# The last group's final norm with its weight multiplied first and its scaling on two engines, the weight in a load of its own, and new priorities for every stage

### Which function is being tuned?

```python
for l in range(DEPTH):                       # DEPTH = 1, D = 1024, D_FF = 3072
    h = rms_norm(x, norm1_g[l])
    proj = h @ w_in[l]                       # lru_x | lru_gate | q | k | v
    out_a = jax.nn.gelu(lru_gate, approximate=True) * lru_h      # gated linear recurrence
    out_b = diff_attention(q, k, v, rel_bias, lam, diff_subln_g[l], lambda_init)
    x = x + jnp.concatenate([out_a, out_b], axis=-1) @ w_out[l]
    h = rms_norm(x, norm2_g[l])
    gate, val = jnp.split(h @ ffn_w_up[l], 2, axis=-1)
    gate = causal_dwconv(gate, ffn_conv_w[l], ffn_conv_b[l])
    x = x + (jax.nn.gelu(gate, approximate=True) * val) @ ffn_w_down[l]
return rms_norm(x, final_norm_g)             # x * rsqrt(mean(x*x) + eps) * final_norm_g
```

### Which lines change?

The priorities of all stages in PLAN have new numbers. The 1,024 KB parameter load is split: bias tables and final norm's weight each have a load and a priority of their own, and the final norm waits for its own load only. In the last group's final norm, the weight is multiplied onto x before the row's factor is known, and the row's factor is applied afterwards, by ScalarE on the first 512 columns and by VectorE on the others. The last tile's second half is computed in two pieces of 256 columns. The addition of eps is taken into the addition of the partial sums of squares. The other groups' final norm only waits for another buffer.

```diff
-    "FR": {"N": (-0.318, -1.092), "A": (-1.631, -0.671), "F1": (0.13, -0.402), "G": (0.018, -1.389),
-           "F2": (0.288, 0.813), "F3": (0.817, 1.141), "L": (0.377, 0.666), "B": (-0.747, -0.372),
-           "C": (0.547, 0.884)},
-    "PR": {"N0": (-5.509, -8.439), "N1": (-6.381, -4.624), "V": (-6.155, -7.131, 0.451), "G": (-12.893, -12.775, -7.771),
-           "L0": (-7.126, -6.791), "Q": (-7.886, -0.058, 3.529), "K": (-6.342, -5.595, 5.867), "L1": (-3.662, 2.031),
-           "B0": (-9.964, -3.844), "B1": (-4.53, 0.632), "C": (-13.175, -7.901)},
-    "P": [(0.102, 4.001), (-0.101, -2.459), (13.135, 1.015), (-11.499, 0.335), (1.0, 2.782)],
-    "E": [-0.236, -0.043, -0.107, 0.186, 0.101, 0.438],
-    "WB": 3.045,
-    "S": [-22.905, -9.248, -7.986, -10.983, -5.134],
+    "FR": {"N": (-1.677, -0.872), "A": (-2.659, -2.154), "F1": (0.121, -0.769), "G": (-0.466, -2.586),
+           "F2": (0.43, 0.892), "F3": (0.596, 1.137), "L": (0.365, 0.722), "B": (-0.68, -0.731),
+           "C": (0.805, 0.841)},
+    "PR": {"N0": (0.707, -10.66), "N1": (-6.457, -2.161), "V": (-5.773, -4.347, -4.297), "G": (-13.845, -11.752, -12.529),
+           "L0": (-7.372, -7.069), "Q": (-6.604, -0.896, 1.46), "K": (-8.529, -4.385, 2.01), "L1": (-3.946, 1.34),
+           "B0": (-12.017, -1.736), "B1": (-2.654, 0.863), "C": (-13.569, -6.311)},
+    "P": [(0.147, 3.202), (-3.421, -3.117), (8.396, -3.991), (-12.797, -2.703), (0.926, 2.676)],
+    "E": [-0.166, -0.063, 0.047, 0.042, -0.044, 1.055],
+    "WB": 4.116,
+    "S": [-17.339, -10.12, -7.687, -8.223, -4.5, -5.238],
...
-        node({"sp": 0.1}, lambda e: e.dma_start(out=prm[:, nsmall:npar], in_=par_d[:, nsmall:npar]), writes=[b_prmb],
-             dma=(npar - nsmall) * 512, tag="prm", pri=SP_[4], behind=[x0[0][0].ld])
+        nbias = pk_off["gfb"][0]
+        for a, b, bf, k in ((nsmall, nbias, b_prmb, 4), (nbias, npar, b_gfb, 5)):
+            node({"sp": 0.1}, lambda e, a=a, b=b: e.dma_start(out=prm[:, a:b], in_=par_d[:, a:b]), writes=[bf],
+                 dma=(b - a) * 512, tag="prm", pri=SP_[k], behind=[x0[0][0].ld])
...
             sl = [s_ for ks in range(3) for s_ in dn(1, ks, pr, "A")]
             for t in range(NT):
                 v = vx[t]
-                h, hd = VT(P_hb), [Buf(), Buf()]
+                h = VT(P_hb)
                 ssn, rsn, ssh = "ssnf%d%d" % (gi % 2, t), "rsnf%d%d" % (gi % 2, t), "ssn2%d%d" % (gi % 2, t)
-
-                def sq(c2, h=h, v=v, ss=(ssh, ssn)):
-                    cut = slice(c2 * 512, (c2 + 1) * 512)
+                cuts = [slice(512, 768), slice(768, 1024)] if t == NT - 1 else [slice(512, 1024)]
+                hd = [Buf() for c in range(1 + len(cuts))]
+
+                def sq(cut, ss, b_x, h=h, v=v):
+                    n = cut.stop - cut.start
                     def f(e):
                         o, i = hb[:, h.s, cut], slot[:, v.s, cut]
                         if e is nc.scalar:
-                            return e.activation(out=o, in_=i, func=AF.Square, scale=1.0 / 32.0, accum_out=smv(ss[c2]))
+                            return e.activation(out=o, in_=i, func=AF.Square, scale=1.0 / 32.0, accum_out=smv(ss))
                         return e.scalar_tensor_tensor(out=o, in0=i, scalar=1.0 / 1024.0, in1=i, op0=ALU.mult, op1=ALU.mult,
-                                                      accum_out=smv(ss[c2]))
-
-                    node({"act": act_us(512, "sb", acc=True), "dve": dve_us(512, acc=True)}, f, reads=[v],
-                         writes=[h, b_sm[ss[c2]]], tag="fin", lk=True)
-
-                sq(0)
-                p = VT(P_ps)
-                for k, (b_s, w) in enumerate(sl):
-                    def part(e, k=k, w=w, p=p, t=t):
-                        for kk in range(4):
-                            last = e.matmul(bank(p), lhsT=aT[:, k * 4 + kk, t * 128:(t + 1) * 128], rhs=w()[:, kk, :],
-                                            start=(k == 0 and kk == 0), stop=(k == 5 and kk == 3))
-                        return last
-
-                    op("pe", MMC / 2, part, reads=[b_s] + b_aT[k * 4:k * 4 + 4], writes=[p], tag="dn")
-                op("dve", dve_us(512), lambda e, v=v, p=p: e.tensor_tensor(
-                    out=slot[:, v.s, 512:], in0=bank(p), in1=slot[:, v.s, 512:], op=ALU.add), reads=[p], writes=[v], tag="res")
-                sq(1)
-                op("dve", 0.15, lambda e, ssn=ssn, ssh=ssh: e.tensor_tensor(out=smv(ssn), in0=smv(ssn), in1=smv(ssh), op=ALU.add),
-                   reads=[b_sm[ssh]], writes=[b_sm[ssn]])
-                rstd(ssn, rsn, 1, EPS)
-                for c2 in range(2):
-                    cut = slice(c2 * 512, (c2 + 1) * 512)
-                    op("dve", dve_us(512, ptr=1), lambda e, v=v, rsn=rsn, cut=cut: e.scalar_tensor_tensor(
-                        out=slot[:, v.s, cut], in0=slot[:, v.s, cut], scalar=smv(rsn), in1=pv("gfb", cut.start, cut.stop),
-                        op0=ALU.mult, op1=ALU.mult), reads=[v, b_sm[rsn], b_prmb], writes=[hd[c2]], tag="fin", lk=True)
+                                                      accum_out=smv(ss))
+
+                    node({"act": act_us(n, "sb", acc=True), "dve": dve_us(n, acc=True)}, f, reads=[v, b_x],
+                         writes=[h, b_sm[ss]], tag="fin", lk=True)
+
+                def gain(cut, b_x, v=v):
+                    op("dve", dve_us(cut.stop - cut.start), lambda e: e.tensor_tensor(
+                        out=slot[:, v.s, cut], in0=slot[:, v.s, cut], in1=pv("gfb", cut.start, cut.stop), op=ALU.mult),
+                       reads=[v, b_gfb], writes=[b_x], tag="fin", lk=True)
+
+                def scaled(cut, eng, b_x, v=v, rsn=rsn):
+                    n = cut.stop - cut.start
+
+                    def f(e):
+                        xs = slot[:, v.s, cut]
+                        if e is nc.scalar:
+                            return e.activation(out=xs, in_=xs, func=AF.Identity, scale=smv(rsn))
+                        return e.tensor_scalar(out=xs, in0=xs, scalar1=smv(rsn), scalar2=None, op0=ALU.mult)
+
+                    op(eng, act_us(n, "sb", ptr=1) if eng == "act" else dve_us(n, ptr=1), f,
+                       reads=[v, b_sm[rsn]], writes=[b_x], tag="fin", lk=eng == "dve")
+
+                first = slice(0, 512)
+                sq(first, ssh, hd[0])
+                gain(first, hd[0])
+                parts = [ssn] + ["ssn2%d%d" % (1 - gi % 2, t)] * (len(cuts) - 1)
+                for cut, ss, b_x in zip(cuts, parts, hd[1:]):
+                    p = VT(P_ps)
+                    n = cut.stop - cut.start
+                    for k, (b_s, w) in enumerate(sl):
+                        def part(e, k=k, w=w, p=p, t=t, cut=cut, n=n):
+                            for kk in range(4):
+                                last = e.matmul(bank(p)[:, 0:n], lhsT=aT[:, k * 4 + kk, t * 128:(t + 1) * 128],
+                                                rhs=w()[:, kk, cut.start - 512:cut.stop - 512],
+                                                start=(k == 0 and kk == 0), stop=(k == 5 and kk == 3))
+                            return last
+
+                        op("pe", MMC / 2 * n / 512, part, reads=[b_s] + b_aT[k * 4:k * 4 + 4], writes=[p], tag="dn")
+                    op("dve", dve_us(n), lambda e, v=v, p=p, cut=cut, n=n: e.tensor_tensor(
+                        out=slot[:, v.s, cut], in0=bank(p)[:, 0:n], in1=slot[:, v.s, cut], op=ALU.add), reads=[p, v], writes=[b_x], tag="res")
+                    sq(cut, ss, b_x)
+                for ss in parts[:-1]:
+                    op("dve", 0.15, lambda e, ss=ss, ssh=ssh: e.tensor_tensor(out=smv(ssh), in0=smv(ssh), in1=smv(ss), op=ALU.add),
+                       reads=[b_sm[ss]], writes=[b_sm[ssh]])
+                last_ss = parts[-1]
+                op("dve", 0.15, lambda e, ss=last_ss, ssh=ssh: e.scalar_tensor_tensor(
+                    out=smv(ssh), in0=smv(ss), scalar=EPS, in1=smv(ssh), op0=ALU.add, op1=ALU.add),
+                   reads=[b_sm[last_ss]], writes=[b_sm[ssh]])
+                op("pool", 0.55, lambda e, rsn=rsn, ssh=ssh: e.tensor_tensor(out=smv(rsn), in0=smv(ssh), in1=smv("mhalf"), op=ALU.pow),
+                   reads=[b_sm[ssh], b_sm["mhalf"]], writes=[b_sm[rsn]])
+                for cut, b_x in zip(cuts, hd[1:]):
+                    gain(cut, b_x)
+                scaled(first, "act", hd[0])
+                for cut, b_x in zip(cuts, hd[1:]):
+                    scaled(cut, "dve", b_x)
+                for cut, bs in ((first, hd[:1]), (slice(512, 1024), hd[1:])):
                     node({"sp": 0.1}, lambda e, v=v, t=t, cut=cut: e.dma_start(out=out_d[x_rows(gi, t), cut], in_=slot[:, v.s, cut]),
-                         reads=[v, hd[c2]], dma=262144, tag="st")
+                         reads=[v] + bs, dma=262144, tag="st")
         def stage_E(gi):
```

(4 more changed lines are left out.)

### What did one profiled run look like?

One profiled execution on the slowest core, in us unless ns is written; L12 is line 12 of the kernel. 1 busy time (PEld: TensorE's weight loads), 2 busy tenths in 40 slices (PEclk: granted clock), 3 DMA queues, 4 the chain that ended last, 5 costly groups with the idle time before them and its releaser, 6 DMA issues.

```text
span 1708.5 us, 33044 instructions; the slowest of 8 cores (1702.4 to 1708.5 us)
## 1 busy us (share of the span) xinstructions
PE 1672.2 (98%) x10115; PEld 818.5 (48%) x10115; DVE 1126.3 (66%) x2380; ACT 1086.3 (64%) x1537; POOL 301.6 (18%) x496
## 2 busy tenths in 40 slices
PE   9988999999999999999999999999999999999998
PEld 4444444444544554455544554455544555444443
DVE  3687875646885968259565598636975369754943
ACT  6888865538975875458765577556775487731611
POOL 2224320001221212111111031201211012210100
PEclk9999999999999999999999999999999999999999
DMA  9955799966387456843747765864659535555642
GB/s 282 278 168 197 220 312 308 298 193 222 119 241 247 155 176 201 232 135 134 236 128 222 213 197 198 245 185 144 185 180 258 162 106 200 191 199 179 236 162 75
DMA packets 170413, 342.37 MB, mean 200 GB/s; under 512 B 77824, under 2 KB 78080, under 8 KB 170112
## 3 DMA queue, kind: packets, MB, share of 16 engines
q1 hardware_dynamic: 170240, 340.26, 63.7%
HBM read 267.86 MB, written 56.62 MB: 190 GB/s over the span
## 4 chain that ended last, share of the span: by engine, by line
PE 84%; DMA 5%; issue 3%; ACT 3%; DVE 3%; POOL 1%; SPq 0%; DVEq 0%; ACTq 0%; POOLq 0%
PE pb L901 46%; PE pb L919 25%; PE pb L1211 6%; PE pb L1173 4%; DMA slot<-wslab 2%; PE pb L1454 1%; DMA slot<-x 1%; DMA KT<-w_in 1%; DMA Va<-w_in 1%; POOL sm L887 1%; DMA KT<-w_up 1%; ACT PT L1201 1%; ACT slot L816 0%; PE pb L754 0%; DMA Va<-w_down 0%
## 5 line engine op out<-in xcount | busy, mean ns | idle before, releaser
L901 PE MATMUL pb<-hT,slot 128*128 128x512 bf16 x3584 | 805.2, 379 | 4.0 <-DMA slot<-wslab 1.8
L901 PEld LDWEIGHTS pb<-hT,slot 128*128 128x128 bf16 x3584 | 341.6, 98 | 415.0 <-issue 26.8
L1201 ACT ACTIVATE PT<-pb,prm 128x1024 bf16<-128x1024 f32 (+1 forms) x288 | 296.9, 1063 | 90.0 <-PE pb L1173 47.3
L919 PE MATMUL pb<-slot,aT 128*128 128x512 bf16 x1536 | 349.1, 379 | 2.5 <-DVE slot L1371 0.9
L919 PEld LDWEIGHTS pb<-slot,aT 128*128 128x128 bf16 x1536 | 145.2, 98 | 179.8 <-issue 16.6
L1371 DVE TENSOR_TENSOR slot<-pb,slot 128x512 f32<-128x512 f32 x180 | 123.3, 687 | 116.0 <-PE pb L919 114.4
L1361 DVE TENSOR_TENSOR aT<-pb,aT 128x512 bf16<-128x512 f32 x192 | 129.5, 685 | 77.4 <-PE pb L901 73.0
L1211 PEld LDWEIGHTS pb<-Va,PT 128*128 128x128 bf16 x2176 | 138.4, 98 | 56.1 <-issue 18.2
L1211 PE MATMUL pb<-Va,PT 128*128 128x129 bf16 x2176 | 157.7, 221 | 5.4 <-DVE acp L1246 5.3
L1038 DVE SCALAR_TENSOR_TENSOR facc<-raw,prm,facc 128x512 f32<-128x512 f32 x192 | 143.2, 751 | 14.1 <-ACT facc L1032 8.1
L1038 DVE SCALAR_TENSOR_TENSOR aT<-raw,prm,facc 128x512 bf16<-128x512 f32 x192 | 144.6, 762 | 2.7
(11 more groups left out here) (147 smaller groups left out, 1586.9 us busy)
## 6 DMA issues: line engine op xcount, KB each, us to landing
slot<-wslab SPq DMA_DIRECT2D x326, 512.0 KB, 4.8
slot<-x SPq DMA_DIRECT2D x80, 512.0 KB, 7.7
wslab<-slot SPq DMA_DIRECT2D x50, 512.0 KB, 8.4
out<-slot SPq DMA_DIRECT2D x28, 512.0 KB, 4.4
x<-slot SPq DMA_DIRECT2D x24, 512.0 KB, 3.8
KT<-w_up SPq DMA_DIRECT2D x20, 512.0 KB, 7.7
Va<-w_up SPq DMA_DIRECT2D x20, 512.0 KB, 8.2
KT<-w_in SPq DMA_DIRECT2D x10, 512.0 KB, 10.5
```

Of the source, the lines that this page charges most:

```text
L901: last = e.matmul(bank(p), lhsT=w[:, kk, cc * 128:(cc + 1) * 128], rhs=src[:, hf * 4 + kk, :], start=(hf == 0 and kk == 0), stop=(hf == 1 ...
L919: last = e.matmul(bank(p), lhsT=src[:, k0 + hf * 4 + kk, t * 128:(t + 1) * 128], rhs=w[:, kk, :], start=(hf == 0 and kk == 0), stop=(hf == ...
L1201: ex = op("act", act_us(2 * N, ptr=1), lambda e: e.activation(out=PT[:, pt.s, :, 0:N], in_=psum[:, s.s:s.s + 2, 0:N], func=AF.Exp, bias=pv ...
```

### How fast was the old version?

| what | us |
|---|---|
| median of 3 runs | 1712.02 (1712.01 to 1714.06) |
| the profiled execution: its own time | 1710.35 |
| the profiled execution: span, first to last instruction of the slowest core | 1708.5 (cores 1702.4 to 1708.5) |
| TensorE matmul busy (PE) | 1672.2 (98%) |
| VectorE (DVE), ScalarE (ACT), GpSimd (POOL) busy | 1126.3, 1086.3, 301.6 |
| mean of the DMA traffic | 200 GB/s, 342.37 MB |

### What was predicted before the run?

The prediction took TensorE to bound the kernel: 1712.0 us less 1.0 at the tail and 2.5 from the new priorities gives 1708.5 us, between 1700 and 1716, with chances of 0.46 faster, 0.30 the same and 0.24 slower.

### What happened to the run time?

About level: a run takes 0.38% more time than it did.

| | before | changed |
|---|---|---|
| median of all runs | 1713.51 us (12 runs) | 1719.34 us (12 runs, 1716.99 to 1724.62) |
| median without the two runs above 1900 us | 1713.06 us (10 runs) | 1719.34 us (12 runs) |
| ratio, with its 95% interval | | 1.0038 (1.003 to 1.0047) |
| the profiled execution: time | 1710.35 us | 1723.58 us |
| the profiled execution: spans of the cores | 1702.4 to 1708.5 us | 1706.4 to 1722.0 us |

What follows compares the result with a forecast made beforehand.

Steps and rivals of the forecast that it cites:

- The later groups have nothing to give: From 800 to 1000 us TensorE is busy 199.22 of 200 us at full clock, so nothing is won there.
- A gain of 2.5 us from the idle times up to 200 us: New priorities win 2.5 us from TensorE's idle 13.25 us (100 to 200 us) and 1.94 us (30 to 60 us); sign uncertain.
- The strongest way to a slower time: Where DMA is full, three 0.5 MB weight slabs arrive later, 1.6 us each: about 1716 us; chance of slower 0.24.
- The end gives 1.0 us: Behind the last matmul, a shorter final norm chain, less a charge, gives about 1.0 us, below 0.1% of the time.
- the 1.4 us that were added up: Behind the last matmul: 0.5 us from narrower pieces, 0.3 from dropping the eps addition, about 0.6 from the scalings.
- 0.4 was charged: At the end, a 0.4 us loss for 48 half-width matmuls instead of 24 and two stores starting nearly together.
- The split load moves no fewer bytes: Splitting the parameter load lets a needed half come earlier but moves no fewer bytes; no size of its own.

### Why was the prediction wrong?

The forecast was 1708.5 us, between 1700 and 1716: 2.5 us won by the new priorities and 1.0 at the end of the kernel. Measured were 1719.34 us. The main cause of the measured outcome: the new priorities put the work of the later groups in an order in which more weight slabs (512 KB loads of weights) arrive after TensorE needs them. On six of the eight cores (in both traces the other two lack some matmul records), TensorE's waits for slabs behind 440 us grew from 3.6 to 8.0 us a core, and all its waits there from 7.9 to 14.6. With half of each slab's bytes left out from its third use on, the old order took 1706.38 us and the new one 1705.42, where they had taken 1713.06 and 1719.34 with whole slabs: what the new order had cost was gone. Point by point:

- *"The later groups have nothing to give", as TensorE was busy 199.22 of 200 us there.* This is the step that failed. It was right about winning and was used as if it also ruled out losing: the sum had no term for the later groups. From 440 to 560 us TensorE was idle 1.3 us before and 4.6 after, from 1200 to 1400 us 1.3 and 2.7 (means of the same six cores). A stretch almost without idle time, in which the new numbers move work too, has next to nothing to win and can lose.
- *A gain of 2.5 us from the idle times up to 200 us.* It did not come. TensorE's waits up to 440 us were 19.3 us a core and are 19.2 (the same six cores). The room seen from 30 to 200 us was there, and the new order did not use it. The idle times gave the room and not the share of it that would be won; the 2.5 us had been called an estimate with an uncertain sign.
- *The strongest way to a slower time: slabs that arrive late, three of them on the chain at 1.6 us each, 1716 us.* The mechanism was the right one; its place and its count were not. It was put into the first groups, where the DMA engines were 0.99 busy. It happened in the later groups, where they are about 0.6 busy, on 12 waits a core for 6. There the load of a slab goes out when a buffer comes free and takes 4.7 us at the median, in both kernels; the new order more often leaves less matmul work than that. For 70 of 286 loads a core TensorE's queue already stood waiting when the slab landed, where it had been 51. In one wait the buffer came free at 994.14 us, the load landed at 999.70, and TensorE stood for 1.4 us. With half of the bytes of all transfers of x rows left out in the later groups, the waits for slabs fell from 8.0 to 4.7 us a core and the time to 1713.60 us, so traffic beside the slabs has a part in the waits. "DMA: Bandwidth & Descriptors" of the Trainium skill, in its section "Issuing engines are not separate DMA queues", says that DMAs run on the same 16 DMA engines and interleave there, whichever engine started them. This run agrees in so far as the slabs gained by what other transfers no longer moved, with 3.3 us less of waiting; all of these were issued by SyncE, so what the page says of several issuing engines is not tried here.
- *The end gives 1.0 us, from a shorter chain of the final norm behind the last matmul.* Right in mechanism, but it missed a term. The computing behind the last matmul fell from 4.40 to 3.11 us, close to the 1.4 us that were added up. The two stores, started nearly together, took 0.67 us longer (2.89 us for 2.22), where 0.4 was charged for them and the narrower matmuls; the latter cost 0.06 us. Not seen was what the split parameter load does to the end: with 697 transfers on SyncE's queue instead of 696 the last store falls on the first of the 24 semaphores that SyncE waits for in order, and 23 more waits come behind it, 1.83 us for 0.30. So the end got 0.9 us longer. With the new final norm alone, and 696 transfers, it was 0.7 us shorter on the mean core (6.25 us for 6.92), and the time was 1711.63 us beside 1712.10, which is within the noise.
- *The split load moves no fewer bytes.* So it was, and the one effect of it that was measured is the one at the end; it was never tried by itself.

The mean spans of the two profiled executions are 8.4 us apart (1705.7 and 1714.1), on the six cores as on all eight. On the six, 6.6 us of it are TensorE's idle times over 0.15 us: behind 440 us 4.4 more for slabs, 3.4 more for ScalarE, 1.5 less for VectorE and 0.4 more for the rest, and 0.1 less up to 440 us. The end has 0.9 us, idle times under 0.15 us have 0.7, and TensorE's busy time 0.1. So slabs are a little over half of it by the trace, and the waits for ScalarE, which the prediction did not have either, are the next. When the slabs were halved, the waits behind 440 us were 3.5 us a core in the old order and 3.9 in the new one, and the mean spans of all eight cores 1699.9 and 1700.5 us. In the new order the waits for ScalarE fell with them from 4.3 to 3.1 and those for VectorE from 1.8 to 0.6; by which way halving acts on these was not tried. Why the new order leaves less work between a buffer's release and the slab's use, that is, which of its numbers does it, stays open too. With the old numbers for the later groups' stages alone the kernel took 1724.7 us, with those for the first groups alone 1748.4, so no part of the numbers could be blamed by itself.

### What carries over to other kernels?

Where the bottleneck engine has almost no idle time, a new order can win no more than that and can lose far more, so ask first how far ahead of its use each prefetch lands, and give a late prefetch its place in the sum; halving the bytes of the suspected transfers in both orders is a quick way to see whether they carry the difference. Numbers that work as one set are tested whole: here half of the old with half of the new was slower than either whole set and told nothing of either. And count what a change adds to a round of semaphores, as one more transfer anywhere can move the last store to the front of the final waits.

### What did the runs show of the hardware?

A slab of 512 KB, with all 8 cores at work, landed 3.7 us after its issue when none of the core's other transfers was under way, 4.6 us with one, 5.8 with three and 8.3 with five (means over all cores of the kernel before, behind 440 us). The DMA engines' mean share there was about 0.6, so a moderate mean share goes with transfers that take twice as long as others.

Twenty-three waits on semaphores that had long been reached took SyncE 1.5 us together, some 0.07 us each. Whether they cost time hung on whether they stood ahead of the last store's landing or behind it: 0.30 us from the landing to the end of the span in the kernel before and with the new final norm alone, 1.83 us in every profiled core of the changed kernel.
